# Output projections in blocks of 512 rows by 512 columns instead of 1024 rows by 256 columns

## The diff under test

The two output weights are loaded as four quarters of 512 rows by 512 columns: quarters 0 and 1 are the upper rows (row blocks 0 to 3) of the left and the right columns, quarters 2 and 3 the lower rows. An output tile is 128 tokens by 512 columns, started by quarter 0 or 1 and finished by quarter 2 or 3, so a matmul streams 512 columns instead of 256. Quarters 0 and 1 wait for row blocks 0 to 3 alone. In the mixer ScalarE splits panel 2 after the first of its three copies instead of after the last. The sums are signalled where their last quarter ends.

```diff
@@ -167,7 +167,7 @@
 GAINS_AT = {n: TT * (1 + HALVES * k) for n, k in POST_AT.items()}
 
 
-SUM_STEPS = [1 if n in ("pc", "pa") else 3 for n, _ in POSTS]
+SUM_STEPS = [{"pc": 2, "pa": 1}.get(n, 3) for n, _ in POSTS]
 SUM_AT = {n: sum(SUM_STEPS[:k]) for n, k in POST_AT.items()}
 UNITS = TT * PE_HEADS
 
@@ -454,6 +454,9 @@
         def rows_1024(w, c, n=PC):
             return w[:, c:c + n].rearrange("(k p) n -> p k n", p=P)
 
+        def quarter(w, j):
+            return w[j // 2 * 512:(j // 2 + 1) * 512, j % 2 * 512:(j % 2 + 1) * 512].rearrange("(k p) n -> p k n", p=P)
+
         block = ctx.enter_context(nc.Block())
 
 
@@ -505,7 +508,7 @@
                         sp.dma_start(dst[a * HD:(a + 1) * HD], src).then_inc(raw_ready[p % SLOTS], 16)
                     p += 1
             for j in range(4):
-                load(p, rows_1024(io["w_out"][0], j * PC))
+                load(p, quarter(io["w_out"][0], j))
                 p += 1
             for j in range(3):
                 load(p, rows_1024(io["peer_w_q"][0], j * PC))
@@ -574,7 +577,7 @@
                         p += 1
             load_spare(SPARE["ffn1"], ffn_up(1))
             for j in range(4):
-                load(FIRST["conv_out"] + j, rows_1024(io["w_conv_out_2"][0], j * PC))
+                load(FIRST["conv_out"] + j, quarter(io["w_conv_out_2"][0], j))
             load_ffn(1, SPARE["ffn1"], kv_cols(1, 1))
             for n, (w, j) in enumerate(((1, 0), (1, 2), (1, 3), (0, 2), (0, 3))):
                 load(FIRST["kv"] + n, kv_cols(w, j))
@@ -1004,7 +1007,8 @@
             for n, f in enumerate((slice(0, 4), slice(4, 6), slice(6, 8))):
                 act.wait_ge(m_added, 3 + n)
                 nc.scalar.activation(xh[:, f, :], m_t[:, f, :], ACT.Copy).then_inc(m_hi, 1)
-            split(FIRST["w_out"] + 2)
+                if n == 0:
+                    split(FIRST["w_out"] + 2)
             p = FIRST["w_out"] + 3
             act.wait_ge(raw_ready[p % SLOTS], LANDED[p])
             act.wait_ge(panel_used, FIRST["w_out"])
@@ -1250,7 +1254,8 @@
             split_spare(SPARE["ffn1"])
             for j in range(3):
                 split(FIRST["conv_out"] + j + 2)
-            post("pc", project_sums("pc", "conv_out"))
+            post("pc", [[(sum_ready, SUM_AT["pc"] + 1), (sum_ready, SUM_AT["pc"] + 2)],
+                        [(panel_used, FIRST["conv_out"] + 3), (panel_used, FIRST["conv_out"] + 4)]])
             turn_tile("f1", 1)
             ffn(1, SPARE["kv"])
             post("p1", down_sums("p1", 1), out=kvh)
@@ -1655,7 +1660,7 @@
 
                 for b in range(HALVES):
                     if t:
-                        dve.wait_ge(panel_used, FIRST["w_out"] + 2 * (b + 1))
+                        dve.wait_ge(panel_used, FIRST["w_out"] + 3 + b)
                     else:
                         dve.wait_ge(out_summed, b + 1)
                     xc = x[:, t, b * 512:(b + 1) * 512]
@@ -2188,6 +2193,15 @@
                     last = exact3(out, lh[:, k, r], ll[:, k, r], wh[:, k, c], wl[:, k, c], k == 0, k == KD - 1)
                 return last
 
+            def quarter_tile(p, j, t, out, lh, ll, ks=range(KD // 2)):
+
+                wh, wl = views(p, KD // 2)
+                r = slice(t * P, (t + 1) * P)
+                for k in ks:
+                    d = j // 2 * (KD // 2) + k
+                    last = exact3(out, lh[:, d, r], ll[:, d, r], wh[:, k, :], wl[:, k, :], d == 0, d == KD - 1)
+                return last
+
             def panel_a(p, m=0, i=0, stream=None, rh=xh, rl=xl):
                 begin(p, m, i)
                 for f in range(2):
@@ -2426,9 +2440,14 @@
 
             w0, q0 = FIRST["w_out"], FIRST["peer_q"]
 
-            def out_tile(j, t, ks=range(KD)):
-
-                return token_tile(w0 + j, t, bank(2 * t + j // 2)[:, j % 2 * PC:(j % 2 + 1) * PC], ks=ks)
+            def out_tile(j, t, ks=range(KD // 2)):
+
+                if not t:
+                    begin(w0 + j)
+                for k in ks:
+                    pe.wait_ge(m_lo, (1, 1, 2, 3)[(j // 2 * 4 + k) // 2])
+                    last = quarter_tile(w0 + j, j, t, bank(2 * t + j % 2), xh, xl, (k,))
+                return last
 
             def turn_rows(t, g):
 
@@ -2477,27 +2496,21 @@
                     last.then_inc(panel_used, 1)
 
             pe.wait_ge(evacuated, EVAC[w0])
-            for j in range(4):
-                begin(w0 + j)
-                if j == 0:
-                    for n, ks in enumerate((range(0, 4), range(4, 6), range(6, 8))):
-                        pe.wait_ge(m_lo, n + 1)
-                        out_tile(j, 0, ks)
-                else:
-                    last = out_tile(j, 0)
-                    if j % 2:
-                        last.then_inc(out_summed, 1)
+            out_tile(0, 0)
+            out_tile(1, 0)
             out_tile(0, 1).then_inc(panel_used, 1)
+            for j in (2, 3):
+                out_tile(j, 0).then_inc(out_summed, 1)
+            out_tile(1, 1).then_inc(panel_used, 1)
             turn_rows(0, 0)
-            out_tile(1, 1, range(0, 2))
+            out_tile(2, 1, (0,))
             turn_rows(0, 1)
-            out_tile(1, 1, range(2, 4))
+            out_tile(2, 1, (1,))
             pe.wait_ge(x_added, HALVES)
             query(0, 0)
-            out_tile(1, 1, range(4, 6))
+            out_tile(2, 1, (2,))
             first_scores(0)
-            out_tile(1, 1, range(6, 8)).then_inc(panel_used, 1)
-            out_tile(2, 1).then_inc(panel_used, 1)
+            out_tile(2, 1, (3,)).then_inc(panel_used, 1)
             out_tile(3, 1).then_inc(panel_used, 1)
             query(0, 1)
             for h in range(2, PE_HEADS):
@@ -2694,8 +2707,23 @@
             with pe.Fori(1, 4) as j:
                 for w in range(3):
                     panel_a(p0 + 2 + w, 3, j - 1)
-            pe.wait_ge(cv_lo, 3)
-            project("conv_out", yh, yl, late=(cv_lo, 4))
+            p0 = FIRST["conv_out"]
+
+            def conv_out_tile(j, t):
+
+                begin(p0 + j)
+                for k in range(KD // 2):
+                    pe.wait_ge(cv_lo, (j // 2 * 4 + k) // 2 + 1)
+                    last = quarter_tile(p0 + j, j, t, ACC[:, 2 * t + j % 2, :], yh, yl, (k,))
+                return last
+
+            for j in range(2):
+                conv_out_tile(j, 0)
+                conv_out_tile(j, 1).then_inc(panel_used, 1)
+            for j in (2, 3):
+                conv_out_tile(j, 0).then_inc(sum_ready, 1)
+            for j in (2, 3):
+                conv_out_tile(j, 1).then_inc(panel_used, 1)
             ffn(1, "f1")
             p0 = FIRST["kv"]
             first_pair("kv", "kv", kvh, kvl)
```

## The computation

```python
# first block: merged branches, then the output weight, then the expert layer
m = gm[:, :, 0] * (o_sb @ w_sb) + gm[:, :, 1] * (o_nsa @ w_nsa) + gm[:, :, 2] * (o_hg @ w_hg)
x = x + m @ w_out
x = x + peer_ffn(rms_norm(x, norm_ffn), ...)   # scores, top 16 experts, gather of their rows
...
# second block: short convolution
gate_b, gate_c, u = jnp.split(h @ w_in, 3, axis=-1)
z = lax.conv_general_dilated(gate_c * u, w_conv[:, None, :], ...)   # causal, width 3, by channel
m = (gate_b * z) @ w_out
x = x + rms_norm_2(m, g[3])
```

## The kernel as it stood

| what | value |
|---|---|
| time, median of 3 runs | 2068.1 us (2067.37 to 2069.46) |
| the profiled execution: its time, its span | 2067.32 us, 2065.6 us |
| TensorE (PE) busy | 1880.1 us, 91% |
| VectorE (DVE) busy | 1283.1 us, 62% |
| ScalarE (ACT) busy | 779.2 us, 38% |
| mean DMA rate | 240 GB/s; 417 to 422 GB/s in the gather of the expert rows |
| DMA share and rate, 380 to 390, 390 to 400, 400 to 410 us | 0.19, 50 GB/s; 1.00, 395 GB/s; 1.01, 425 GB/s |
| granted TensorE clock, 345 to 395, 440 to 460, 1300 to 1350 us | 0.97, 0.83, 1.00 |
| mixer's output: last branch matmul and first output matmul | 348.77 and 348.89 us |
| mixer's output: low part of panel 2 | 356.17 to 358.46 us |
| token tile 0 of the mixer's output added to x (second half) starts | 366.03 us |
| one matmul of 256 columns behind another | every 0.12 us |

### One profiled run, no edit

The page is one execution under the profiler, slowest core; times in us unless marked ns, Lnnn a source line. Parts: engine busy times, 40 slices in busy tenths (PEclk is TensorE's granted clock), DMA queues, the critical chain, the costliest instruction groups (busy, mean ns, idle before and its releaser), DMA issues.

```text
span 2065.6 us, 30992 instructions
## 1 busy us (share of the span) xinstructions
PE 1880.1 (91%) x11358; PEld 1517.4 (73%) x11358; DVE 1283.1 (62%) x2536; ACT 779.2 (38%) x1309; POOL 417.8 (20%) x536
## 2 busy tenths in 40 slices
PE   7999999987777868788889999999999999879998
PEld 7999899943333323333479989999989999769997
DVE  4546856777777777777654456654464445666444
ACT  4446243222222222222253344443364334555333
POOL 4000000355545554556310000000000000110000
PEclk9989999999988988988999999999999999879999
DMA  8323355699999999999965555555655555414552
GB/s 234 103 70 115 82 162 165 245 417 422 422 422 422 421 421 422 422 422 422 403 211 188 184 183 171 167 192 183 201 165 185 188 187 183 143 46 159 183 183 102
DMA packets 231417, 496.74 MB, mean 240 GB/s; under 512 B 21654, under 2 KB 182567, under 8 KB 198567
## 3 DMA queue, kind: packets, MB, share of 16 engines
q1 hardware_dynamic: 188432, 221.36, 34.0%
q0 software_dynamic: 38224, 273.04, 32.1%
q10 hardware_dynamic: 4678, 1.21, 0.3%
HBM read 494.53 MB, written 1.05 MB: 240 GB/s over the span
## 4 chain that ended last, share of the span: by engine, by line
PE 68%; DMA 15%; DVE 7%; POOL 4%; issue 3%; ACT 2%; DVEq 0%; POOLq 0%; ACTq 0%
PE ps L2144 43%; PE acc L2144 24%; DMA rows_xl<-in_peer_uv,idx_now 14%; POOL rows_lo L714 1%; DMA rows_lo<-in_peer_uv,idx_now 1%; POOL rows_xh L714 1%; DVE arena L1746 0%; DVE arena L1750 0%; DVE arena L1753 0%; DVE lo L1359 0%; POOL rstd L629 0%; POOL idx_now L707 0%; DVE arena L2093 0%; DVE arena L1575 0%; DVE arena L2095 0%
## 5 line engine op out<-in xcount | busy, mean ns | idle before, releaser
L1359 DVE TENSOR_TENSOR lo<-raw,hi 128x2048 fp32r<-128x2048 f32 x198 | 451.8, 2284 | 318.4 <-ACT hi L773 318.3
L2144 PE MATMUL ps<-xh,hi 128*128 128x256 f32 x1896 | 540.3, 285 | 2.6 <-DVE xl L1380 2.1
L2144 PE MATMUL ps<-xl,hi 128*128 128x256 f32 x1896 | 538.0, 284 | 0.0
L2144 PE MATMUL ps<-xh,lo 128*128 128x256 f32 x1896 | 538.0, 284 | 0.0
L773 ACT ACTIVATE hi<-raw 128x2048 fp32r<-128x2048 f32 x198 | 376.4, 1904 | 264.9 <-PE ps L2144 230.4
L2144 PEld LDWEIGHTS ps<-xh,hi 128*128 128x128 f32 x1896 | 364.6, 192 | 5.9 <-issue 4.3
L2144 PEld LDWEIGHTS ps<-xl,hi 128*128 128x128 f32 x1896 | 364.7, 192 | 1.5
L2144 PEld LDWEIGHTS ps<-xh,lo 128*128 128x128 f32 x1896 | 364.6, 192 | 0.1
L624 POOL TENSOR_SCALAR ss<-ss 128x1 f32<-128x1 f32 x28 | 9.4, 337 | 1029.5 <-ACT arena L1155 871.9
L2144 PE MATMUL acc<-rows,diag 128*128 128x512 f32 x192 | 115.6, 766 | 78.3 <-ACT diag L1074 76.5
L2144 PE MATMUL acc<-arena,diag 128*128 128x512 f32 x384 | 174.5, 600 | 6.5 <-ACT diag L1074 5.9
(11 more groups left out here) (410 smaller groups left out, 3313.0 us busy)
## 6 DMA issues: line engine op xcount, KB each, us to landing
raw<-in_w_ffn_gate SPq DMA_DIRECT2D x44, 1024.0 KB, 5.3
raw<-in_w_ffn_down SPq DMA_DIRECT2D x44, 1024.0 KB, 5.0
raw<-in_w_ffn_up SPq DMA_DIRECT2D x41, 1024.0 KB, 5.4
raw<-in_w_in SPq DMA_DIRECT2D x29, 1024.0 KB, 5.3
raw<-in_w_conv_in SPq DMA_DIRECT2D x11, 1024.0 KB, 5.2
raw<-in_w_kv SPq DMA_DIRECT2D x6, 1024.0 KB, 5.3
raw<-in_w_out SPq DMA_DIRECT2D x4, 1024.0 KB, 5.1
raw<-in_w_conv_out SPq DMA_DIRECT2D x4, 1024.0 KB, 7.5
```

What stands on the lines that cost most here:

```text
L1359: v.tensor_tensor(lo[s][:, 0:WORDS[p]], raw[s][:, 0:WORDS[p]], hi[s][:, 0:WORDS[p]].bitcast(F32), ALU.subtract).then_inc(lo_done, 1)
L2144: return nc.tensor.matmul(out, l, r, start=first, stop=last)
```

## Measured

The edit hardly moved the run time (-0.3%).

| | median | runs | against the kernel before |
|---|---|---|---|
| kernel before | 2068.78 us | 6 (2067.37 to 2071.8) | |
| with the change | 2062.51 us | 6 (2060.49 to 2064.23) | 0.997, 95% interval 0.996 to 0.9981 |

The change makes the kernel faster by about 6.3 us of 2068.8 (0.3%; by the interval 3.9 to 8.3 us). The profiled execution took 2062.89 us with a span of 2061.2 us, 4.4 us less span than the profiled one of before.

The account below looks back on a forecast made before the run. TensorE was taken to bound both stages, though not always fed. From 2068.1 us, 3.2 for the mixer and 2.4 for the convolution came off, giving 2062.5, put at 2062.8 as some may be taken back; range 2060.2 to 2066.0.

Parts of the forecast that it names:

- Mixer: Mixer's output: with TensorE's waits filled, token tile 0 is complete at 362.8 instead of 366.0, 3.2 us earlier.
- a restart at a lower clock: Mixer's output before the change: after each wait TensorE restarts below full clock, so 78 matmuls take 10.89 us instead of 9.4.
- the long matmul after each wait: Mixer's output before the change: matmuls of 0.38 and 0.58 us behind the two waits, read as less than full clock.
- Gather: Expert rows behind token tile 0: transfers run at a share of 1.0 for 600 us, so the whole gather shifts by 3.2 us.
- Convolution: Convolution's output: ends at 1331.5 instead of 1334.2, 2.7 us less, of which perhaps 2.4 reach the feed-forward.
- a new wait of 0.9 us for block 2's low part: Convolution's output: four blocks end at 1319.6, block 2's low part is ready at 1320.5, so TensorE waits 0.9 us.
- The way to end slower: Both stages: longer split waits for blocks 2 and 3, or lower clock in longer TensorE runs; about 2073 us; slower, chance 0.05.
- a clock of 0.83 at 440 to 460 us: Kernel before, 440 to 460 us: clock of 0.83 taken to show that a longer unbroken TensorE run can draw a lower clock.
- The widths themselves: Both output projections: twelve 512-column matmuls take 2.75 us against 2.88 for 24 narrow ones; eight tiles lose 1.0 us.

## Review

### Why the prediction was right

The main cause is that work which was ready moved into waits of TensorE that stood on the chain. With the same blocks, widths and transfers but TensorE's waits left empty, the kernel took 2072.37 us, 4.0 more than the kernel before beside it, where the change takes 6.3 off.

- The forecast was 2062.8 us, between 2060.2 and 2066.0; measured were 2062.51, from 2068.78.
- Mixer: forecast were 3.2 us, from two waits of 2.64 and 1.02 us and a restart at a lower clock. Token tile 0 was complete at 362.93 us instead of 366.03, and the stretch up to it is 2.9 us shorter. The difference comes out of the parts: before, four tiles of 2.88 us, 3.7 us of waits and 1.5 us at the lower clock make 16.7 us; after, five blocks of 2.75 us make 13.8, although one of them is work for token tile 1. Of the 2.9 us, 1.2 need the earlier split of the third weight panel (panel 2): with that split late again the stretch was 20.99 us instead of 19.79.
- The lower clock is there, but behind one wait and not both. The forecast took the long matmul after each wait (0.38 and 0.58 us) for a restart at less than full clock. Before the first wait TensorE had been fully busy at clock 1.00 up to 350 us. Behind that wait, from 353.13, the clock was still 1.00: only the first matmul was long, and those after it started every 0.12 us. Behind the second wait, from 355.12, it ran at half clock until 358. The price of 1.5 us was taken from the matmuls behind the second wait, so the sum stands. After the change the clock never falls below 1.00 there. Two matmuls behind each wait and the windows (window; length; PE, PEld, DVE, ACT and POOL busy with counts; granted clock; DMA share; GB/s) of the kernel before:

```profile
353.35 0.28 PE L2144 MATMUL ps<-lo,xh 128*128 128x256 f32 x1
353.47 0.28 PE L2144 MATMUL ps<-hi,xl 128*128 128x256 f32 x1
...
355.50 0.41 PE L2144 MATMUL ps<-lo,xh 128*128 128x256 f32 x1
355.71 0.41 PE L2144 MATMUL ps<-hi,xl 128*128 128x256 f32 x1
```

```profile
346.00:350.00 4.00, 4.00 (x36) 4.00 (x35) 3.06 (x2) 0.91 (x1) 0.00 (x0) 1.00 0.16 57
350.00:353.00 3.00, 0.49 (x5) 0.28 (x3) 2.87 (x6) 0.63 (x1) 0.00 (x0) 1.00 0.51 142
...
356.00:357.00 1.00, 1.00 (x7) 1.00 (x7) 0.83 (x1) 1.00 (x2) 0.00 (x0) 0.50 0.00 0
...
358.00:359.00 1.00, 1.00 (x11) 1.00 (x10) 1.00 (x2) 0.00 (x0) 0.00 (x0) 1.00 0.00 0
```

  And those of the kernel after, both stages:

```profile
345.00:395.00 50.00, 48.02 (x313) 41.14 (x312) 35.41 (x120) 17.17 (x36) 10.81 (x16) 1.00 0.50 174
1300.00:1350.00 50.00, 47.48 (x305) 42.55 (x305) 34.09 (x48) 24.22 (x40) 4.04 (x9) 1.00 0.48 160
```

  The Trainium skill, "TensorE: Matmul & The Clock Gate", Part 1 (The HAM clock gate), says that the slow state is the default, that activity releases it, and that there are two states, 1.2 and 2.4 GHz. The trace agrees that there are two levels, 0.50 and 1.00, and matmuls of 256 columns start every 0.213 us at the lower one, which is 256 columns at 1.2 GHz.
- Gather: forecast was that it passes the gain on, as its transfers run at a share of 1.0. With the mixer's part alone the kernel took 2065.22 us instead of 2068.39, so it does: token tile 0 was complete 3.2 us earlier and the experts' sums, behind the gather, 3.9 us earlier.
- Convolution: forecast were 2.4 us, with a new wait of 0.9 us for block 2's low part. The stage is 2.19 us shorter, in the kernel with both parts and in that with the convolution's part alone (2065.62 us), and the wait is 1.1 us.
- The convolution's term was sized a little off, 0.2 us high by the trace and 0.4 low by the times: the two parts measured alone are 3.2 and 2.8 us, against 3.2 and 2.4 forecast, all within their intervals.
- The way to end slower named later splits and a lower clock under longer unbroken work. The wait for the split was 1.1 us in the convolution, near the 0.9 reckoned. The clock went the other way: in the stretches read here it fell behind pauses, and the unbroken runs of the two projections kept 1.00. The forecast had read a clock of 0.83 at 440 to 460 us as a sign of the opposite. It is none: TensorE was busy throughout from 436 to 444 us at 1.00, worked 0.3 of the 4 us from 448 to 452, and had 0.50 in the 4 us behind that. Nor does the price of that way come out as written, about 2073 us: 5 us on top of the forecast of 2062.8 make 2067.8; 2073 is 5 us on top of the kernel before, with the whole gain gone too.
- The widths themselves bring little. A projection of 96 matmuls at 0.229 us takes 22.0 us, of 192 at 0.12 us 23.0. In the kernel with the waits left empty, which keeps the wide blocks, no such gain is left: its two stages are 1.8 and 2.0 us longer than before. No run has the wide blocks in an order that leaves each wait as it was, so that microsecond is not shown by itself.

### What to carry to other kernels

When an operand arrives in parts, look at what the tile shape makes each tile need: a tile that needs all of it turns every late part into a wait, and cutting the contraction, not the columns, lets the first tiles run on what is there. Price such a wait on TensorE with the matmuls behind it, not by its idle time alone, as they can run at half clock for some microseconds. Once the wait is filled, look for what ends next; here it was the split of the next panel. Moving one instruction on another engine, ScalarE's part of that split, was worth 1.2 of the 2.9 us in the mixer's output.

### What the runs showed of the hardware

A pause of TensorE cost much more than its own length where the clock fell behind it, and little where it did not. In the convolution's output of the kernel before, after 2.3 us without work, the clock stayed at 1.00, and 156 matmuls took 18.99 us where 18.7 would do. In the mixer's output before it was 1.00 behind a pause of 2.64 us and 0.50 behind one of 1.02 us that came 0.8 us of work later; the loss was 1.5 us. In the kernel with the new blocks but the waits left empty the clock was 0.50 behind both pauses: 1.7 us were lost after one of 3.3 us (48 matmuls in 12.70 us instead of 11.0) and 1.6 after one of 3.9. The length of the last pause alone did not tell which way it went.

A long first matmul behind a wait is no sign of a lower clock. It took 0.38 us behind the pause of 2.64 us and 0.39 behind that of 2.3, both at 1.00, with the matmuls behind it 0.12 us apart. The distance between the following ones tells: 0.213 us at 0.50.

At full clock a matmul follows another after 0.120 us with 256 columns and 0.229 with 512, some 13 to 16 ns more than the columns take at 2.4 GHz. The Trainium skill, "TensorE: Matmul & The Clock Gate", section "Wait — 56ns, not 53.3ns?", has about 2.5 ns for that addition and 215.7 ns for 512 columns. The three-matmul products in fp32r of this kernel do not agree with that, and the measurement decides: the sums here use 0.120 and 0.229 us.
